# The order of the first dot products and of the output columns on VectorE, in a one-core transformer block

**Trace summary.** The page is one execution under the profiler, slowest core; times in us unless marked ns, Lnnn a source line. Parts: engine busy times, 40 slices in busy tenths (PEclk is TensorE's granted clock), DMA queues, the critical chain, the costliest instruction groups (busy, mean ns, idle before and its releaser), DMA issues.

```text
span 2158.7 us, 22188 instructions
## 1 busy us (share of the span) xinstructions
PE 1865.7 (86%) x6551; PEld 1106.9 (51%) x6551; DVE 1291.7 (60%) x2180; ACT 585.2 (27%) x1064; POOL 727.5 (34%) x624
## 2 busy tenths in 40 slices
PE   9999999999999999999977777777777777777777
PEld 7888887878888786544422222222222222222222
DVE  6554557787766556776356556556556556556444
ACT  5544445555544443111111111111111101111101
POOL 2000011010000002755455455445455545545542
PEclk9999999999999999999999999999999999999999
DMA  8667753444456678999999999999999999999997
GB/s 278 188 175 208 221 160 111 126 126 126 136 171 238 186 235 308 398 412 409 421 422 421 421 422 422 422 422 421 422 422 421 422 422 422 422 422 422 421 422 321
DMA packets 164611, 699.85 MB, mean 324 GB/s; under 512 B 15633, under 2 KB 25905, under 8 KB 98257
## 3 DMA queue, kind: packets, MB, share of 16 engines
q0 software_dynamic: 74176, 537.35, 60.1%
q1 hardware_dynamic: 90384, 161.89, 24.0%
q10 hardware_dynamic: 2, 0.01, 0.0%
HBM read 697.10 MB, written 2.10 MB: 324 GB/s over the span
## 4 chain that ended last, share of the span: by engine, by line
PE 55%; DMA 38%; issue 4%; DVE 1%; POOL 1%; ACT 0%; POOLq 0%; DVEq 0%; ACTq 0%
DMA v_ring<-in_peer_v_dram,idx_v 32%; PE banks L1240 11%; PE banks L772 10%; PE banks L774 10%; PE banks L773 10%; DMA big<-in_peer_u_dram,idx_u 6%; PE banks L1209 4%; PE banks L894 2%; PE banks L750 1%; PE banks L1130 1%; DVE big L2328 1%; PE banks L878 1%; POOL v_ring L629 1%; PE banks L885 1%; PE banks L1177 1%
## 5 line engine op out<-in xcount | busy, mean ns | idle before, releaser
L1240 PE MATMUL banks<-v_ring,kxT 128*128 128x512 f32 x1920 | 883.8, 604 | 268.9 <-DMA v_ring<-in_peer_v_dram,idx_v 267.8
L2328 DVE SCALAR_TENSOR_TENSOR big<-big,xn 128x2048 f32<-128x2048 f32 x256 | 586.8, 2292 | 417.8 <-DMA big<-in_peer_u_dram,idx_u 410.2
L1240 PEld LDWEIGHTS banks<-v_ring,kxT 128*128 128x128 f32 x1920 | 347.7, 190 | 802.4 <-ACT kxT L1715 392.9
L629 POOL DMA_INDIRECT v_ring<-in_peer_v_dram,idx_v x240 | 291.1, 1213 | 411.2 <-PE banks L1240 369.8
L620 POOL DMA_INDIRECT big<-in_peer_u_dram,idx_u x256 | 361.3, 1411 | 198.2 <-DVE big L2328 94.9
L1811 DVE TENSOR_TENSOR ws<-wraw,ws 128x1024 fp32r<-128x1024 f32 (+1 forms) x248 | 294.9, 1195 | 187.5 <-ACT ws L1360 185.4
L1715 ACT ACTIVATE kxT<-ident,ga 128x128 f32<-128x128 f32 x240 | 95.4, 401 | 954.8 <-PE banks L1240 951.5
L1360 ACT ACTIVATE ws<-wraw 128x1024 fp32r<-128x1024 f32 (+1 forms) x248 | 254.5, 1032 | 218.7 <-PE banks L774 201.9
L772 PE MATMUL banks<-ws,xr 128*128 128x512 f32 x736 | 293.9, 399 | 0.9 <-DVE h L2102 0.9
L774 PE MATMUL banks<-ws,xr 128*128 128x512 f32 x736 | 287.3, 390 | 0.0
L773 PE MATMUL banks<-ws,xr 128*128 128x512 f32 x736 | 286.6, 389 | 0.0
(11 more groups left out here) (314 smaller groups left out, 1518.9 us busy)
## 6 DMA issues: line engine op xcount, KB each, us to landing
wraw<-in_w_in_dram SPq DMA_DIRECT2D x152, 512.0 KB, 3.6
wraw<-in_w_out_dram SPq DMA_DIRECT2D x32, 512.0 KB, 4.1
wraw<-in_w_xkv_dram SPq DMA_DIRECT2D x16, 512.0 KB, 6.6
wraw<-in_w_branch_da_dram SPq DMA_DIRECT2D x16, 512.0 KB, 3.8
wraw<-in_w_branch_nsa_dram SPq DMA_DIRECT2D x16, 512.0 KB, 4.2
wq<-in_peer_wq_dram SPq DMA_DIRECT2D x10, 512.0 KB, 12.3
wraw<-in_w_xq_dram SPq DMA_DIRECT2D x8, 512.0 KB, 3.6
wb<-in_peer_wq_dram SPq DMA_DIRECT2D x8, 512.0 KB, 7.3
```

Of the source, the lines that this page charges most:

```text
L629: nc.gpsimd.indirect_dma_start(v_ring[:, r, :], None, peer_v[0], bass.IndirectOffsetOnAxis(ap=idx_v[par][:, j:j + 1], axis=0)).then_inc(v_ ...
L1240: last = nc.tensor.matmul(V_BANKS[c][n], diag[:, r, :], v_ring[:, r, n * NW:(n + 1) * NW], start=(first and j == 0), stop=(final and j == ...
L2328: V.scalar_tensor_tensor(out=u_ring[:, r, :], in0=u_ring[:, r, :], scalar=1.0, in1=xn3[:, par, :], op0=ALU.mult, op1=ALU.mult, accum_out=d ...
```

**Starting point.**

| | us |
|---|---|
| three runs, median | 2162.77 |
| lowest, highest | 2161.73, 2165.39 |
| the profiled execution, first to last instruction (span) | 2158.7 |
| what the median has beyond that span | 4.1 |
| TensorE busy | 1865.7 (86%) |
| VectorE busy | 1291.7 (60%) |
| POOL busy | 727.5 (34%) |
| data moved | 699.85 MB, of it 537.35 MB in gathers |

**Computes.**

```python
h = h + memory_cross_attention(rms_norm(h, norm_x_g), rms_norm(mem, norm_mem_g), w_xq, w_xkv, w_xo)
h = h + peer_ffn(rms_norm(h, norm_ffn_g), peer_wq, keys1, keys2, peer_u, peer_v)
# inside peer_ffn, per token and head (8 heads):
q = xc @ wq                                  # 2 x 128 numbers
v1, i1 = top_k(q[:half] @ keys1.T, 16)       # of 128
v2, i2 = top_k(q[half:] @ keys2.T, 16)
sc, ci = top_k(all 256 sums v1 + v2, 16)
e = i1[ci // 16] * 128 + i2[ci % 16]         # 16 experts of 16384
g = softmax(sc)
a = gelu(U[e] @ xc)                          # 16 dot products of 2048
out += (g * a) @ V[e]
```

**Modification.** In the loop over unit 0's slots on VectorE, the first two dots now come directly behind the index decoding; the four column blocks of half 1 stand one behind each of dots 1 to 4; `mean_h(1)` stands behind the last of them; `route_weights` of unit 0 moves from behind dot 6 to behind dot 7; unit 1's `route_keys` from behind dot 7 to behind dot 9, its `route_pairs` from 9 to 10, its `route_weights` from 12 to 13. No instruction is added or taken away, and no other engine's order changes.

```diff
             first_route_more()
             first_route_rest()
-            for p in range(X_H):
-                xo_out(X_H + p)
-                dot(0, 0, p)
-            mean_h(1)
-            for j in range(X_H, PK):
+            for j in range(PK):
                 dot(0, 0, j)
-                if j == 6:
+                if 1 <= j <= X_H:
+                    xo_out(X_H + j - 1)
+                if j == X_H:
+                    mean_h(1)
+                if j == 7:
                     route_weights(0, 0)
-                if j == 7:
+                if j == 9:
                     dve.wait_ge(tp_free[G_H0S[1] % 2], G_H0S[1] // 2 + 2)
                     route_keys(scores[:, 256:512])
-                if j == 9:
+                if j == 10:
                     route_pairs(1, 1)
-                if j == 12:
+                if j == 13:
                     route_weights(1, 1)
```

**Forecast.** TensorE was taken to bound up to POOL's wait at 978.64 us, then DMA bytes at a fixed rate. Stall 3.2 plus clock 1.7, other parts 0, gave 4.9 us: 2162.8 to 2167.7 us, range 2161.8 to 2170.7.

**Effect.** New time over old: 1.0022, so close to no change.

| | before | after |
|---|---|---|
| median, us | 2163.68 (14 runs) | 2166.47 (14 runs) |
| lowest, highest | 2160.38, 2166.26 | 2164.80, 2171.25 |
| span of the profiled execution | 2158.7 | 2163.1 |
| ratio to before, 95% interval | | 1.0022 [1.0015, 1.0029] |

The change costs 0.22%, 4.8 us by the ratio (3.2 to 6.3). The profiled span is 4.4 us longer. A span alone is a rough measure here: executions of one and the same code differ by up to 4.6 us ahead of the seam (the first transposes of half 1 begin between 854.22 and 858.84 us in the fourteen profiles of this text), which is why most of what follows is counted from those transposes.

What follows compares the result with a forecast made beforehand.

Steps and rivals of the forecast that it cites:

- The 4.1 us that I put on top of the span: Whole kernel: the median of the runs shown lies 4.1 us above the profiled span, added to reach the forecast median.
- Part 1: DMA pause at 848 to 850 us: dots 0 and 1 begin earlier, so the pause shrinks by 1.4 to 2.7 us.
- Part 2: Third transposes of half 1: block 6 comes 4.61 us later, so TensorE stands idle 3.2 us longer.
- Does it reach the end?: TensorE from 856 to POOL's wait at 978.64 us: the delay is carried whole, 3.2 us; lower bound 0.
- Part 3: TensorE behind its 3.6 us idle time: the clock drops to 0.50 and costs 1.7 us more; bounds 0 and 3.4.
- Part 4: Later mean and gathers behind it: DMA engines can run dry 1 to 3 us at about 865 and 877; cost 0.
- Part 5: Unit 1's searches: indices decoded at about 887 to 888 us instead of 886, nothing waits; cost 0.
- The clock that holds: Rival, TensorE behind the stall: the clock stays full, sum 3.2 us, 2166.0 us; chance 0.27.
- That the earlier refill wins: Rival, pause at 848 to 850 us: DMA engines bound throughout, 1.4 to 2.7 us less, 2160.1 to 2161.4; chance 0.10.
- That both sides cancel: Rival, seam: ScalarE's copies come otherwise or TensorE's stall is under 1.5 us, time stays 2162.8 us; chance 0.08.

Runs made afterwards that it cites:

- one_piece: Changed kernel with one dot ahead of the column blocks, query piece between second and third transposes, ScalarE's first two copies ahead of block 6's square; ratio to before 0.9996.
- fill_before: Kernel before, with 16 matmuls nobody reads put on TensorE in front of half 1's third transposes; ratio to before 1.0027.
- piece_act: Changed kernel with a query piece between second and third transposes on TensorE, ScalarE's first two copies ahead of block 6's square; ratio to before 1.0008.
- early_u_after: Changed kernel with POOL's gathers of U for unit 2 up to two places ahead of V's slots 8 to 11 of unit 0; ratio to before 1.0027.
- front_only: Kernel before with only the dots, column blocks and mean at the seam moved, unit 1's searches and the weights left in place; ratio to before 1.0022.
- fill8_after: Changed kernel with 8 matmuls nobody reads on TensorE between second and third transposes, filling its idle time; ratio to before 1.0014.
- search_only: Kernel before with only unit 1's searches and the weights moved, the seam's order left as it was; ratio to before 0.9997.
- more_one: one_piece plus POOL's earlier gathers of U, their lead kept by two gathers of U behind each of V's slots 12 to 14; ratio to before 0.9994.
- one_dot: Changed kernel with only one dot ahead of the column blocks, the mean behind dot 4; ratio to before 0.9999.

**Why the prediction was right.**

**The level.** 4.9 us forecast, 4.8 measured (3.2 to 6.3). The span of 2163.6 came out at 2163.1, from two profiles that reach the seam within 0.2 us of each other. The median, 2166.5, is 1.2 us under the 2167.7 I named: the median before rose by 0.9 with the later runs, and the medians are only 2.8 us apart where the ratio of the runs says 4.8. The 4.1 us that I put on top of the span were not a fixed part either. In the changed kernel the profiled run took 2164.80 us with a span of 2163.1, 1.7 more. Taking the same 1.7 for before, an estimate, the other 2.4 of the 4.1 is how far that profiled execution lay under the median of its kernel.

**Part 1, the earlier refill, was wrong, and that did not matter to the level.** I let the DMA engines start 1.4 to 2.7 us earlier. The dots did begin where I put them (844.85, 847.25), and the gather went out 1.25 us earlier, but with an issue of 2.94 us it ended later than before (850.36 instead of 849.61): 849 and 850 us are as empty as before, and the 13 us around them gain 0.2 us and not 1.4 to 2.7. The step left out that dot 1 now runs on VectorE during the issue. The rows of before held it: the gather at 862.84 took 2.48 us beside a dot, the one at 848.67 beside a column block 0.94. Both long issues end 0.8 to 0.9 us behind the end of the dot that had begun before them. one_piece shows 0.94 again at the same place. By the Trainium skill (SBUF — State Buffer, Who interferes with whom) a VectorE instruction with two SBUF inputs contends with a GpSimd instruction that reads SBUF, and not with one that only writes it. The dot has two such inputs, and the trace agrees as to the lengths if the gather's issue counts as reading. Of `tensor_tensor`, another instruction with two inputs, the same section says that a probe did not show it stalling DMA, for a reason that it calls inferred; beside this dot, a `scalar_tensor_tensor`, the issue was held back. Which port it is, no run here shows.

**Part 2, the stall, was right to within 0.2 us.** Block 6's add began at 856.80 (856.59 forecast), TensorE idled 3.64 us (3.6), ended by ScalarE's copy, and was 3.3 us late behind it (3.2).

**Does it reach the end?** Yes, and that is the best supported step: fill_before makes TensorE late and costs 5.8 us, piece_act takes 4 us of the lateness away and costs 1.7, and over thirteen kernels, from 0.5 us early to 6.4 late, the ratio goes with the lateness. My reason was too narrow. I put the handover at the one wait at 978.64. early_u_after halved the queue behind that wait, and the time stayed lost, between 1004 and 1049 us; front_only lost it ahead of that wait, between 889 and 917 us. The chain of waits of before had said so: it stays on TensorE up to 1042 us.

**Part 3, the clock, was right, with some luck**: 0.50 for three windows and 1.6 us of lateness (1.7), by fill8_after. The row it was taken from was a weak ground. The kernel before has two longer waits than that 1.97 us, 2.23 ahead of 1249.01 and 2.26 ahead of 1976.28, and the granted clock is 1.00 behind both. So 1.97 was not the nearest to 3.6 in length, and length alone does not tell: the changed profile has a wait of 2.13 ahead of 1253.86, where the one of 2.23 stood before, and a clock of 0.50 at 1255. Neither this nor a third slow stretch at 1982 can be seen in the transfers, which ran at 422 and 420 GB/s around them, as at 420 around 1168 us before.

**Part 4**: the mean ended at 862.4 (862.1), the gather of slot 8 went out at 865.3, a little past my 863 to 864.5 since `rsqrt` too took 2.57 us, and the DMA engines ran short at 867 to 870 and 879 to 882, where I had 865 and 877. The first gather of V went out at 878.77 and not at about 877: I had moved it by the stall's 3.2 and left out the clock's 1.7, which lies ahead of the query piece it waits for. That all this costs nothing beside TensorE's 4.9 fits the measured total; no run shows it apart.

**Part 5**: cost 0 forecast; search_only 0.9997 [0.9989, 1.0006].

**The rivals.** The clock that holds would have given 3.2; fill8_after is that case, at 3.0 (1.1 to 5.0). That the earlier refill wins is excluded for this change, because it didn't come; in one_piece, where it did come, it was given back by the later mean, so a refill that is kept stays untested. That both sides cancel fell with the stall's 3.64 us, and of the clock there was one slow stretch at the seam: it is back at 1.00 at 863 us.

**What stays open.** By which waits of POOL the lateness turns into lost transfer time: the traces put the loss in different stretches in different kernels. Why it counts whole with any of the orders on POOL tried here, as if the lead of U's gathers could never be used, was not isolated: a kernel with more places in the ring of U was not tried. And whether more_one gains 0.06% can't be told.

**What to carry to other kernels.**

When two engines take turns in holding up a kernel, look at where the chain of waits changes over. Ahead of that point the lateness of the engine on the chain counted whole in these kernels, and a shorter pause of the DMA engines brought nothing that could be measured. Work that is moved ahead of something delays every other engine's reader of what was moved back: here 4.6 us on an engine that is 60% busy took 3.3 from the one that had no idle time at this place, and half as much again was lost to its clock. And an instruction's length is not a constant of its kind: a gather's issue takes 0.94 or 2.94 us, by what VectorE does meanwhile.

**What was not expected of the hardware.**

A POOL gather of 128 rows whose issue begins during a 128x2048 dot on VectorE took 2.94 us (847.42, dot from 847.25 on); beside a 128x512 block it took 0.94 (847.27 in one_piece). The DMA engines ran empty during the long issue, so no full queue explains it. A 128x1 operation of POOL took 2.57 us beside a dot (862.54) and 0.55 without (825.91, in the kernel before). A matmul of 256 fp32 columns in the code is two records of 0.216 us each in fill_before. And TensorE, idle for 3.64 us, had a granted clock of 0.50 in the windows from 859 to 862 us behind it; idle for 1.31 us in piece_act and 1.23 in one_dot, it kept its 1.00.
